# One gather per expert: dot row and value row as one 8 KB row, in a ring of seven entries

### What does this kernel compute?

```python
def peer(x, w_q, keys, w_u, w_v):
    ...                                   # expert: (T, 128) numbers, gate: (T, 128)
    def run(blk):
        xc, ec, gc = blk
        u = jnp.take(w_u, ec, axis=0)
        h = jnp.einsum('cd,ced->ce', xc, u, preferred_element_type=jnp.float32)
        a = (jax.nn.gelu(h, approximate=False) * gc).astype(x.dtype)
        return jnp.einsum('ce,ced->cd', a, jnp.take(w_v, ec, axis=0))
    ...
```

### What does the change do?

The dot and value rows of an expert lie side by side in one table, and one gather brings 8 KB for each token. The ring has seven entries of two rows, which is the memory of the fourteen rows before; an entry is freed by the turns. The dot runs three slots ahead of the scale, where it was sixteen, and the gelu and the coefficients are taken for two slots at a time, where it was eight.

```diff
-BATCH = 8
-AHEAD = 16
+BATCH = 2
+AHEAD = 3
-NU, NV = 6, 8
+NE = 7
-US0, VS0 = K0 + 17, K0 + 27
+US0 = K0 + 21
+VS0 = US0 + AHEAD
...
-        rows = sb("rows", [P, NU + NV, D])
-        u_rows, v_rows = rows[:, 0:NU, :], rows[:, NU:NU + NV, :]
+        rows = sb("rows", [P, 2 * NE, D])
...
+        def entry(g, i):
+            return (g * STEPS + i) % NE
+        def both(g, i):
+            e = entry(g, i)
+            return rows[:, 2 * e:2 * e + 2, :].rearrange("p a b -> p (a b)")
+        def u_row(g, i):
+            return both(g, i)[:, 0:D]
+        def v_row(g, i):
+            return both(g, i)[:, D:2 * D]
...
-            def gather_u(g, i):
+            def gather(g, i):
...
-                pool.wait_ge(u_free, g * STEPS + i + 1)
+                pool.wait_ge(row_free, g * STEPS + i + 1)
                 t, s = divmod(i, SLOTS)
                 pool.indirect_dma_start(
-                    u_rows[:, ring(g, i, NU), :], None, peer_u,
-                    bass.IndirectOffsetOnAxis(ap=ids_peer[:, t, s:s + 1], axis=0)).then_inc(u_in[ring(g, i, NU)], 16)
-            def gather_v(g, i):
-                pool.wait_ge(v_free, g * STEPS + i + 1)
...
+                    both(g, i), None, peer_uv,
+                    bass.IndirectOffsetOnAxis(ap=ids_peer[:, t, s:s + 1], axis=0)).then_inc(row_in[entry(g, i)], 16)
+            for g in range(GROUPS):
+                for i in range(STEPS):
+                    gather(g, i)
...
             def peer(g, m, last):                                       # VectorE
                 if has_slot(g, m + LEAD + AHEAD, last):
                     dot(g, m, m + LEAD + AHEAD)
-                if m % BATCH == 5 and has_slot(g, m + LEAD + BATCH, last):
-                    coefs(g, (m + LEAD) // BATCH + 1)
+                if (m + LEAD + 1) % BATCH == 0 and has_slot(g, m + LEAD + 1, last):
+                    coefs(g, (m + LEAD + 1) // BATCH)
...
             def gelus(g, m, last):                                      # ScalarE
-                if m % BATCH == 2 and has_slot(g, m + LEAD + BATCH, last):
-                    gelu(g, (m + LEAD) // BATCH + 1)
+                if (m + LEAD + 1) % BATCH == 0 and has_slot(g, m + LEAD + 1, last):
+                    gelu(g, (m + LEAD + 1) // BATCH)
...
-        "peer_u": f["peer_w_u"][0],
-        "peer_v": f["peer_w_v"][0],
+        "peer_uv": np.concatenate([f["peer_w_u"][0], f["peer_w_v"][0]], axis=1),
```

More of the change, by code:

```diff
@@ L85 @@
 assert all(a[0] > K0 + 2 * K_FIRST * h + K_FIRST + 4 for h, a in enumerate(FIRST_LISTS))
-assert FIRST_LISTS[0][2] < FIRST_ALONE[0] and FIRST_ALONE[3] < US0 and US0 + BATCH + 1 < VS0 and VS0 + LEAD <= STEPS
+assert FIRST_LISTS[0][2] < FIRST_ALONE[0] and FIRST_ALONE[3] < US0 and BATCH < AHEAD < NE and VS0 + LEAD <= STEPS
 assert FIRST_LISTS[PH - 1][2] < STEPS + A0 + 7 and FIRST_IDS[PAIRS - 2][3] < STEPS
@@ L93, in layer_program @@
 def layer_program(nc, x, lnp, w_lat, w_z, w_kr, b_lat, b_zT, b_krT, b_cqT, gqkv, w_uk, w_uv, b_gate, wstream,
-                  peer_keys, peer_u, peer_v, bout_ones, ident_in, dft_mat, dft_ch, rope_tab, iota_in, mid_sign, out):
+                  peer_keys, peer_uv, bout_ones, ident_in, dft_mat, dft_ch, rope_tab, iota_in, mid_sign, out):
     fp32, i32, u32 = mybir.dt.float32, mybir.dt.int32, mybir.dt.uint32
@@ L183, in layer_program @@
         mid_sgn, mid_row = yo[0:1, 0, 0:EVEN], yo[0:1, 0, 512:1024]
-        w_kr_sb = rows[:, NU + NV - 2, 0:512].rearrange("p (k n) -> p k n", k=KD)
-        dftc = rows[:, NU + NV - 1, 0:2 * FD]
+        w_kr_sb = rows[:, KD + 4, 0:512].rearrange("p (k n) -> p k n", k=KD)
+        dftc = rows[:, KD + 5, 0:2 * FD]
         w_uk_sb = ln[:, 0, :].rearrange("p (k n) -> p k n", k=2)
@@ L257, in layer_program @@
         first_handed, handed, h1_handed = sem("first_handed"), sem("handed"), sem("h1_handed")
-        u_in = [sem(f"u_landed{i}") for i in range(NU)]
-        v_in = [sem(f"v_landed{i}") for i in range(NV)]
-        u_free, scaled, y_read = sem("u_free"), sem("scaled"), sem("y_read")
+        row_in = [sem(f"row_landed{i}") for i in range(NE)]
+        dotted, scaled, y_read = sem("dotted"), sem("scaled"), sem("y_read")
         act_done, coef_done = sem("act_done"), sem("coef_done")
-        v_free, yT_sb, y_ps = (sem(n) for n in ("v_free", "yT_sb", "y_ps"))
+        row_free, yT_sb, y_ps = (sem(n) for n in ("row_free", "yT_sb", "y_ps"))
         var2, std2, out_ready, stored = (sem(n) for n in ("var2", "std2", "out_ready", "stored"))
@@ L272, in positive, with landed @@
             return not isinstance(v, int) or v > 0
[L274 to L280, removed]
+        def entry(g, i):
[7 more added lines that the diff above has]
+            return both(g, i)[:, D:2 * D]
+        def landed(g, i):
+            return row_in[entry(g, i)], 16 * ((g * STEPS + i) // NE + 1)
         def slot_of(g, i):
@@ L357, in gather_u @@
                     pool.wait_ge(handed, g * TILES * PAIRS + i // PSLOTS + 1)
-                pool.wait_ge(u_free, g * STEPS + i + 1)
+                pool.wait_ge(row_free, g * STEPS + i + 1)
                 t, s = divmod(i, SLOTS)
                 pool.indirect_dma_start(
-                    u_rows[:, ring(g, i, NU), :], None, peer_u,
-                    bass.IndirectOffsetOnAxis(ap=ids_peer[:, t, s:s + 1], axis=0)).then_inc(u_in[ring(g, i, NU)], 16)
-            def gather_v(g, i):
-                g, i = slot_of(g, i)
-                pool.wait_ge(v_free, g * STEPS + i + 1)
[L368 to L390, removed]
+                    both(g, i), None, peer_uv,
[3 more added lines that the diff above has]
+                    gather(g, i)
         @block.tensor
@@ L398, in tr @@
                 return nc.tensor.transpose(out_, in_, ident[:, :])
-            for _ in range(NV):
-                pe.nop().then_inc(v_free, 1)
+            for _ in range(NE):
+                pe.nop().then_inc(row_free, 1)
             pe.wait_ge(ident_read, 16)
@@ L566, in front @@
                         if u == 0 and g > 0:
-                            pe.wait_ge(u_free, NU + (g - 1) * STEPS + LEAD + AHEAD)
+                            pe.wait_ge(dotted, (g - 1) * STEPS + LEAD + AHEAD)
                         for k in range(TT):
@@ L732, in peer @@
                 for k in range(KD):
-                    last = mm(acc[:, tok(k)], v_rows[:, ring(g, i, NV), tok(k)], ident[:, :], is_transpose=True,
+                    last = mm(acc[:, tok(k)], v_row(g, i)[:, tok(k)], ident[:, :], is_transpose=True,
                               start=i % SLOTS == 0 and k % 4 == 0, stop=i % SLOTS == SLOTS - 1, skip_group_check=True)
-                last.then_inc(v_free, 1)
+                last.then_inc(row_free, 1)
             def turn_back(g, t):
@@ L786, in normalise @@
                     last.then_inc(done, 1)
-            for _ in range(NU):
-                dve.nop().then_inc(u_free, 1)
             def latents(i):
@@ L1042, in dot @@
                 t = i // SLOTS
-                dve.wait_ge(u_in[ring(g, i, NU)], landed(g, i, NU))
+                dve.wait_ge(*landed(g, i))
                 if in_ps and (i % SLOTS == 0 or again):
@@ L1049, in dot @@
                 h1 = fB[:, :] if in_ps else h1_peer[:, t, :]
-                row = u_rows[:, ring(g, i, NU), :]
+                row = u_row(g, i)
                 b = i // BATCH % 2
                 v.tensor_tensor_reduce(out=row, in0=row, in1=h1, scale=1.0, scalar=0.0, op0=ALU.mult,
-                                       op1=ALU.add, accum_out=dots[:, b, i % BATCH:i % BATCH + 1]).then_inc(u_free, 1)
+                                       op1=ALU.add, accum_out=dots[:, b, i % BATCH:i % BATCH + 1]).then_inc(dotted, 1)
             def coefs(g, k):
@@ L1300, in gelu @@
                 k = i // BATCH
-                act.wait_ge(u_free, g * STEPS + NU + BATCH * (k + 1))
+                act.wait_ge(dotted, g * STEPS + BATCH * (k + 1))
                 s.activation(act_out[:, k % 2, :], dots[:, k % 2, :], ACT.Gelu).then_inc(act_done, 1)
@@ L1307, in scale @@
                     act.wait_ge(coef_done, g * (STEPS // BATCH) + i // BATCH + 1)
-                act.wait_ge(v_in[ring(g, i, NV)], landed(g, i, NV))
                 b = i // BATCH % 2
-                row = v_rows[:, ring(g, i, NV), :]
+                row = v_row(g, i)
                 s.activation(row, row, ACT.Copy,
@@ L1318, in evict @@
                     act.wait_ge(cq_spilled, 16 * (GROUPS - 1))
-                act.wait_ge(v_free, NV + g * STEPS + (t + 1) * SLOTS)
+                act.wait_ge(row_free, NE + g * STEPS + (t + 1) * SLOTS)
                 s.activation(ybuf[:, :], acc[:, :], ACT.Copy).then_inc(yT_sb, 1)
@@ L1368, in _ @@
                 for k in range(LEAD // BATCH + 1):
-                    if m == US0 + BATCH * (k + 1) + 1:
+                    if m == US0 + BATCH * (k + 1):
                         gelu(0, k)
```

### Where does the old version spend its time?

One profiled execution on the slowest core, in us unless ns is written; L12 is line 12 of the kernel. 1 busy time (PEld: TensorE's weight loads), 2 busy tenths in 40 slices (PEclk: granted clock), 3 DMA queues, 4 the chain that ended last, 5 costly groups with the idle time before them and its releaser, 6 DMA issues.

```text
span 3403.0 us, 40329 instructions
## 1 busy us (share of the span) xinstructions
PE 2652.8 (78%) x14180; PEld 2143.1 (63%) x14180; DVE 2233.4 (66%) x5046; ACT 1629.7 (48%) x1839; POOL 2132.9 (63%) x2063
## 2 busy tenths in 40 slices
PE   7989977677888776787887776788887776667676
PEld 4467756566866665666766665667766665555555
DVE  5243068887656677787656677887556776667653
ACT  2111025565555455665545455665545454444445
POOL 1000037777777667777677667777777667777775
PEclk9999988798998996888998886998998976665657
DMA  5122469999999999999999999999999999999998
GB/s 203 51 75 82 151 239 400 377 372 372 407 409 409 409 409 406 400 371 378 410 409 409 409 408 401 394 375 399 409 409 409 409 407 408 407 407 405 401 409 318
DMA packets 341758, 1219.29 MB, mean 358 GB/s; under 512 B 37874, under 2 KB 47091, under 8 KB 341172
## 3 DMA queue, kind: packets, MB, share of 16 engines
q0 software_dynamic: 294912, 1073.87, 80.2%
q1 hardware_dynamic: 34980, 118.92, 9.4%
q10 hardware_dynamic: 11664, 23.92, 1.9%
HBM read 1204.25 MB, written 12.32 MB: 357 GB/s over the span
## 4 chain that ended last, share of the span: by engine, by line
DMA 36%; POOL 19%; PE 18%; DVE 13%; issue 8%; DVEq 4%; ACT 2%; ACTq 0%; POOLq 0%
DMA rows<-in_peer_u,ids_peer 24%; DMA rows<-in_peer_v,ids_peer 12%; POOL rows L369 10%; POOL rows L360 9%; DVE rows L1052 5%; PE acc L733 3%; PE fA L601 2%; ACT rows L1311 1%; PE fA L624 1%; PE fB L624 1%; PE fA L559 1%; PE mB L658 1%; PE mB L577 1%; PE fB L613 1%; PE fB L398 1%
## 5 line engine op out<-in xcount | busy, mean ns | idle before, releaser
L733 PE MATMUL acc<-ident,rows 128*128 128x128 f32 x8192 | 1367.9, 325 | 625.6 <-ACT rows L1311 608.8
L1311 ACT ACTIVATE rows<-rows,coef 128x1024 f32<-128x1024 f32 x1024 | 1169.7, 1146 | 1226.5 <-DMA rows<-in_peer_v,ids_peer 1219.4
L733 PEld LDWEIGHTS acc<-ident,rows 128*128 128x128 f32 x8192 | 1146.7, 168 | 865.8 <-ACT rows L1311 777.6
L360 POOL DMA_INDIRECT rows<-in_peer_u,ids_peer x1024 | 1036.7, 1012 | 784.4 <-DVE ids_peer L1032 312.6
L369 POOL DMA_INDIRECT rows<-in_peer_v,ids_peer x1024 | 1077.7, 1052 | 335.4 <-issue 267.7
L1052 DVE CUSTOM_DVE_ANT_0 rows<-rows,fB 128x1024 f32<-128x1024 f32 x538 | 650.9, 1216 | 375.0 <-DMA rows<-in_peer_u,ids_peer 372.0
L1052 DVE CUSTOM_DVE_ANT_0 rows<-rows,hh 128x1024 f32<-128x1024 f32 x486 | 590.9, 1222 | 344.4 <-DMA rows<-in_peer_u,ids_peer 338.9
L658 PE MATMUL mB<-hT_g,wring 128*128 128x256 f32 x1024 | 250.2, 401 | 1.1 <-ACT hT_g L1273 1.1
L601 PE MATMUL fA<-hT_g,wring 128*128 128x256 f32 x1024 | 239.1, 389 | 0.0
L658 PEld LDWEIGHTS mB<-hT_g,wring 128*128 128x128 f32 x1024 | 204.0, 205 | 29.9 <-ACT hT_g L1273 1.4
L601 PEld LDWEIGHTS fA<-hT_g,wring 128*128 128x128 f32 x1024 | 197.3, 197 | 26.4
(11 more groups left out here) (203 smaller groups left out, 2179.0 us busy)
## 6 DMA issues: line engine op xcount, KB each, us to landing
wring<-in_wstream SPq DMA_DIRECT2D x192, 512.0 KB
rows<-in_peer_u,ids_peer POOLq DMA_INDIRECT x1024, 12.6
rows<-in_peer_v,ids_peer POOLq DMA_INDIRECT x1024, 12.8
hT_spill<-rows ACTq DMA_DIRECT2D x1, 4096.0 KB, 11.8
wring<-in_wstream SPq DMA_DIRECT2D x16, 256.0 KB
hT_g<-hT_spill ACTq DMA_DIRECT2D x4, 1024.0 KB, 15.5
out_h<-ybuf ACTq DMA_DIRECT2D x8, 512.0 KB
S<-in_w_lat SPq DMA_DIRECT2D x1, 2048.0 KB, 12.6
```

What stands on the lines that cost most here:

```text
L360: pool.indirect_dma_start(u_rows[:, ring(g, i, NU), :], None, peer_u, bass.IndirectOffsetOnAxis(ap=ids_peer[:, t, s:s + 1], axis=0)).then_ ...
L733: last = mm(acc[:, tok(k)], v_rows[:, ring(g, i, NV), tok(k)], ident[:, :], is_transpose=True, start=i % SLOTS == 0 and k % 4 == 0, stop=i ...
L1311: s.activation(row, row, ACT.Copy, scale=coef[:, b, i % BATCH:i % BATCH + 1]).then_inc(scaled, 1)
```

### How long did it take before?

| | before |
|---|---|
| profiled execution | 3404.87 us |
| its span | 3403.0 us |
| busy PE / DVE / ACT / POOL | 78% / 66% / 48% / 63% |
| gathers (q0): bytes, share of 16 DMA engines' span | 1073.87 MB, 80.2% |
| mean DMA rate over the span | 358 GB/s |
| chain that ended last, by engine | DMA 36%, POOL 19%, PE 18%, DVE 13%, issue 8% |

### What was expected?

Transfers were taken to set the pace, and lost depth to slow them: 0.16 us on each of some 780 slots under front work, 125 us, none in the last 240, giving 3530 us, range 3300 to 3720.

### Faster or slower?

Run time went up by 2.7%.

The kernel after takes 3503.15 us, the median of 8 runs (3495.61 to 3507.83), against 3408.08 us before (8 runs). The medians are 95 us apart; the ratio, which goes by the means of the runs, is 1.0273 with a 95% interval of 1.0258 to 1.0288, so the kernel got slower. The profiled execution's span is 3492.3 us.

A forecast was written before the change was run, and what follows sets the result against it.

The forecast's parts named there:

- What bounds the kernel: Before the change, transfers set the pace where it acts: DMA share 1.03, 409 GB/s, 2.84 us a slot under front work.
- No engine is near its limit: In the same stretches no engine was taken as limiting; GpSimd's saved issue, 0.94 us per slot, was called off the path.
- The main cause: Ring of row buffers: depth is lost, seven entries held from gather through turning instead of six and eight refilled apart.
- The round of 12 us plus two slots: One entry's round against seven slots: at least 2.4 us per slot, about 3.6 with the median landing of 12.5 us.
- least landing: Start of an entry's round: at least 5.5 us plus 1.3 us for the second half megabyte at 409 GB/s.
- The pair's coefficient behind the next dot: In an entry's round, a pair's coefficient stands behind the dot of the slot after it; two slots of waiting.
- More table loads: Under front work, more gelus between exponentials mean more table loads of 1283 ns in an entry's round.
- The block of 16 matmuls ahead of the turns: Front work in one step ahead of the turns: 16 matmuls of 389 ns, 6.2 us, falling into an entry's round.
- The size, 125 us under front work and none after it: About 3.0 us per slot under front work, 0.16 us more for some 780 slots; no change in the last 240.
- The other side, an end near 3295 us by a rate 4% higher: Seven entries suffice and longer rows lift the transfer rate about 4%, 0.11 us on 1024 slots; faster was given 0.35.

### Why was the prediction right?

The forecast was slower, 3530 us in a range of 3300 to 3720; the kernel took 3503.15 us against 3408.08. The main cause is the depth of the ring. Seven entries, each held from its gather to the turns, keep too few bytes in flight while the next group's front work delays the steps: about 3.6 MB between 1700 and 2300 us against 5.0 before, an estimate from the rate times the median landing (384 GB/s and 9.3 us, 400 GB/s and 12.5 us). With an eighth entry, in the memory of the last norm's gain and bias, which that kernel leaves out, and all else of the change kept, the kernel took 3385.3 us: the whole loss was gone.

**What bounds the kernel: right, with one engine closer than was said.** The prediction said that the transfers set the pace before the change. They ran at 401 GB/s over 600 us under front work, with the 16 DMA engines busy all the time (a share of 1.02 as recorded). It fits that more work on ScalarE did not show: with gelu and coefficients over pairs and the dot three slots ahead, but the two old rings, ScalarE was busy for 107 us more and the kernel took 3407.8 us against 3404.99. "No engine is near its limit" was too strong for GpSimd. Its two issues of a slot, 0.94 us each and 0.30 us between them, take 2.48 us of the 2.56 us that a slot of 1.05 MB takes at the 409 GB/s seen near the end.

**The main cause: right, and shown.** The prediction said that the change takes away depth: one ring of seven, held from gather to turns, in place of six entries freed by the dot and eight asked for late. This is the cause of the 95 us. With six entries the same kernel took 3868 us, with seven 3503, with eight 3385, which is below the kernel before. An entry's round, from one gather into it to the next, makes the number plain. Between 1690 and 2290 us, 3.31 us per gather with six entries is a round of 20 us, and 3.03 us with seven is 21 us: nearly the same round, divided by fewer entries. With eight the slot is back at 2.84 us, and the transfers are full again (403 GB/s).

**The round of 12 us plus two slots: right in the sum, wrong in a part.** The prediction added up an entry's round from landing, dot, two slots of waiting, scale, turns, gelu and hand-offs. It put the least landing at 6.8 us, 5.5 as seen for 4 KB rows plus 1.3 for the second half megabyte; it measured 5.4 us. The 1.3 us was about right, and the 5.5 us was not a least landing: 4 KB rows gathered into the one ring of seven landed in 4.3 us at the least. The Trainium skill ("DMA: Bandwidth & Descriptors", "Anatomy of one DMA — SWDGE (gpsimd) path") fits one transfer on this path as 2.0 us plus its bytes at 436 GB/s, which for 1.05 MB would be 4.4 us, an estimate by that page; the 5.4 us seen lie above it, with other gathers in flight. The rest of the sum holds. With the forecast's 5.2 us for all but landing and waiting and the median landings measured between 1700 and 2300 us, it gives 3.35 us per slot for six entries (landing 8.2 us) and 2.9 for seven (9.3 us); measured were 3.31 and 3.03. These two are estimates made afterwards. The forecast itself only bounded the slot between 2.4 and 3.6 us and chose 3.0; that exactly 3.00 was measured in that stretch is partly luck.

**The pair's coefficient behind the next dot: right, and small.** The prediction saw that the coefficients of two slots stand behind the dot of a later slot and so hold an entry longer. With the coefficients moved ahead of that dot the kernel took 3479.6 us, 16 to 24 of the 95 us back.

**More table loads: right in kind, not shown as a cost.** There are 230 instead of 179, 51 of 1283 ns, 65 us of ScalarE. In the two old rings they cost nothing measurable. In the ring of seven such a load was seen on the chain of waits, but no run took the loads out of it alone.

**The block of 16 matmuls ahead of the turns: wrong in size.** The prediction put it at 6.2 us, 16 times 389 ns. But the matmuls overlap: the page before has 239.1 us busy for 1024 of them, so 16 take 3.7 us, and the trace after shows such a block at 3.46 us.

**The size, 125 us under front work and none after it: the place right, the size too large.** Each group of tokens is two tiles of 128 slots; the first six tiles run beside front work, the last two do not. Against the kernel before, the kernel lost 68 us up to the end of the sixth tile, and 21 us in the last two, where none was forecast. What the forecast left out is the lead of the dot. Before, dot rows are 16 slots ahead, and those 13 slots more than after are 6.8 MB, 17 us at 409 GB/s, which are loaded ahead of the first tile's end and are not left to load at the last. The two old rings with the short lead agree: their first tile ends at 855.3 us instead of 871.3, their last two tiles take 663 instead of 645 us, and the whole takes the same. That kernel also starts the first dot four steps later and the first scale three steps earlier, which no run took apart from the lead.

Measured against that kernel, which has the same lead, the ring of seven loses 16 us up to the first tile's end, 5 to 12 us in tiles with mixing and projections (2, 4, 6), 22 and 23 us in those with attention (3, 5), 8 in the seventh, and gains 6 us in the last. That is 84 us beside front work and 3 us after it. So the front work was the right place, attention more than the block of mixing matmuls that the prediction named. The 125 us were too large because 0.16 us per slot, which is what the stretch from 1700 to 2300 us lost, was taken for all 780 slots; over tiles 2 to 6 the mean loss was 0.11 us.

**The other side, an end near 3295 us by a rate 4% higher: half there.** The rival was that seven entries suffice and longer rows lift the rate by 4%. Without front work seven entries do suffice, and the rate is higher: 419 GB/s near the end, against 409 in the kernel before, 2.4%, and against 409 near the end with the ring of seven filled by two 4 KB gathers. That the length of the rows alone does this is not shown, since 8 KB rows also halve GpSimd's issues, which were close to its limit. Under front work seven entries do not suffice, and where the ring does (eight entries), the kernel ends at 3385 us. The same page of the Trainium skill ("Bandwidth") gives 341 GB/s for a transfer of 1 MB and 425 for one of 16 MB. No run here shows one alone: the gathers of 1.05 MB reached 420 GB/s with several in flight at once. How many matters up to a point: in the last tile as a whole six entries moved 333 GB/s, seven 402 and eight 406.

### What carries over to other kernels?

When transfers set the pace, count how long each buffer is held, not how many bytes the buffers have. Joining two streams in one ring holds both halves from the first load to the last use, and here one entry of 8 KB per partition more or less than seven was worth 118 or 365 us. Before joining, compute the round (landing, every step until free, plus the delays of other work on those engines) over the number of entries, and compare it with the time that the transfers need per entry; if the round is the larger, shorten the hold or find one more entry before anything else. The higher rate that came with the larger row here (419 against 409 GB/s) is worth having only once the ring is deep enough.

### What did the runs show of the hardware that was not expected?

A gather of 128 rows of 8 KB takes GpSimd as long to issue as one of 4 KB rows (937 ns in the median for both). At its fastest it lands about 1.1 us later when other gathers wait as little: 5.4 us against 4.3 for 4 KB rows in the same ring of seven. The kernel before, with more in flight, had 5.5 us for 4 KB rows at the least between 1700 and 2300 us. Each 8 KB row counts as one packet, as each 4 KB row did: 147,456 packets for 1024 gathers and 294,912 for 2048 are 144 a gather either way. With enough in flight the rate was 409 GB/s with 4 KB rows, in two rings and in one, and 419 to 420 with 8 KB rows.
